# Streaming encoder layer on eight cores: paced weight casts, a first scan in two pieces, GELU ahead of the copies, residual additions on VectorE, and the second norm ahead of the pooling sums

## The edit

1. **Casts.** Of the 25 casts that POOL issued from `cast_weights(3)` on, 8 now come by the end of the first pooling (3 as before, 4 within it, 1 behind it), the others at single points of tile 0: two in its pooling gates, three and three among its additions, three at its output projection, six in its feed-forward.
2. **First scan.** `join_blocks` moves from DVE to POOL (ACT copies the PSUM slot to SBUF for it); in tile 0 the second `decay`, `turn_back` and `states_out` move behind products 1, 3 and 5 of the gates; the state-space rows and columns move from gates 4 to 7 of br 1 and 0, 1 of br 2 to gates 0 to 5 of br 2, and `glu` behind all of br 2. ACT makes ypT in tile 0.
3. **Norm.** PE adds the squares for the second norm of tile j-1 between the groups of `front(j)`, from the third on; ACT makes them there, and also copies the pooling inputs (`up_out`).
4. **Residuals** are added by DVE behind each scale, both "out" and "dn".
5. **Pooling of tile j+1**: only the first sum stays ahead of `make_h`; the differences go into turns 0 and 1 of `ffn(j)`, the product to turn 2, ypT to turn 3.
6. **GELU** of turn jq-1 comes ahead of the copies of turn jq on ACT, its gate ahead of the convolution of turn jq on DVE.

```diff
@@ pe_prog.front @@
                 if j and ot == 0:
                     st_step(mains[j - 1], 6)
                     st_step(mains[j - 1], 7)
+                    st_open(("n", "ffn", j - 1))
+                elif j and ot >= 2:
+                    st_step(mains[j - 1], ot - 2)
...
             for ot in range(4):
                 group(("pq", j, ot), t, 8, lambda kc: v1[:, kc, ot * 128:(ot + 1) * 128], lambda kc: hT[:, kc, :])
+                if j:
+                    st_step(mains[j - 1], ot + 2)
...
+            if j:
+                st_step(mains[j - 1], 6)
+                st_step(mains[j - 1], 7)
@@ pe_prog.back @@
-            gate_branch(t, 1, 4, wg, wb, 2, 1024, ypT, beside=lambda ot: s5_rows(t, ot - 4))
+            gate_branch(t, 1, 4, wg, wb, 2, 1024, ypT, beside=(lambda ot: s5_rows(t, ot - 4)) if j else None)
...
+                gate_branch(t, 2, 0, wg, wb, 2, 1024, ymT, beside=lambda ot: s5_rows(t, ot))
+                wl = weights("glu")
+                gate_branch(t, 2, 4, weights("gate21"), wb, 2, 1024, ymT, beside=lambda ot: s5_columns(t, ot - 4) if ot < 6 else None)
+                glu(t, wl)
@@ act_prog.front @@
+                if j and ot == 2:
+                    x2_square(mains[j - 1], 0)
...
+            for ot in range(4):
+                if j:
+                    x2_square(mains[j - 1], ot + 1)
+                if ot < 2:
+                    if j:
+                        up_out(t, ot)
+                    continue
                 ap, fr = full_wait(ac, ("pq", j, ot))
                 ac.copy(out=halves(qT[:, ot - 2, :], t), in_=ap[:, :, 0:hn]).then_inc(fr, 1)
+            if j:
+                for kc in range(5, 8):
+                    x2_square(mains[j - 1], kc)
@@ act_prog.ffn @@
                 u = NFF * j + jq
+                if jq:
+                    gelu(t, jq - 1)
                 ap, fr = full_wait(ac, ("a", j, jq))
...
-                if jq:
-                    gelu(t, jq - 1)
@@ dve_prog @@
+        def resid_add(t, which, ot):
+            n = t["n"]
+            x = xb_of(t)
+            u = tf_at[(which, t["j"], ot)]
+            v.wait_ge(s_rd, rd_count(which, t["j"]) - 7 + ot)
+            v.tensor_tensor(out=x[:, ot, 0:n], in0=x[:, ot, 0:n], in1=tf[:, u % 3, 0:n], op=ALU.add).then_inc(s_x2, 1)
...
                 product(t, 1, ot)
+
+                if j == 0 and ot == 1:
+                    for pt in scan_parts(t)[1:]:
+                        decay(t, pt)
+                if j == 0 and ot == 3:
+                    turn_back(t)
+                if j == 0 and ot == 5:
+                    states_out(t)
...
             for ot in range(8):
                 resid_scale(t, "out", ot)
+                if ot:
+                    resid_add(t, "out", ot - 1)
+            resid_add(t, "out", 7)
...
+                if jq:
+                    gate(jq - 1)
                 freed(v, ("a", j, jq))
...
-                if jq == 0 and j + 1 < NM:
+                if jq < 2 and j + 1 < NM:
+                    pool_inputs(mains[j + 1], jq)
+                if jq == 3 and j + 1 < NM:
                     yp_out(mains[j + 1])
@@ pool_prog @@
+        def join_blocks():
+            freed(po_, ("r", 0))
+            part = jsum.rearrange("p r (g k) -> p g r k", k=NPB)
+            S = Sst[:, 0]
+            step(po_.tensor_copy(out=S, in_=part[:, :, :, NPB - 1]))
+            for k in range(NPB - 2, -1, -1):
+                po_.tensor_tensor(out=ct1[:], in0=S, in1=A1k[:], op=ALU.mult).then_inc(s_pl, 1)
+                n_self[0] += 1
+                tt(ct2[:], S[:, :, ::-1], A2k[:], ALU.mult)
+                tt(ct1[:], ct1[:], part[:, :, :, k], ALU.add)
+                tt(S, ct1[:], ct2[:], ALU.add)
+            po_.memset(tick[:, 3:4], 0.0).then_inc(s_s0, 1)
...
-            if j:
-                add_resid(mains[j - 1], "dn")
+            if j == 0:
+                for ot in (2, 5):
+                    full_wait(po_, ("b", j, 1, ot))
+                    cast_weights(1)
...
-                if j == 0:
+                if j == 0 and ot % 3 == 0:
                     cast_weights(1)
...
-                if j == 0 and n_cast[0] < len(CAST_ORDER):
+                if j == 0 and ot % 3 == 0:
                     cast_weights(1)
...
-            add_resid(t, "out")
+            if j == 0:
+                for ot in (1, 5):
+                    full_wait(po_, ("out", j, ot))
+                    cast_weights(1)
+            if j == 0:
+                cast_weights(1)
             if j + 1 < NM:
                 pooling(mains[j + 1])
+            if j == 0:
+                for jq in (1, 4, 7, 10, 13, 16):
+                    full_wait(po_, ("a", j, jq))
+                    cast_weights(1)
...
         cast_weights(3)
+        join_blocks()
         first_pooling(mains[0])
-        cast_weights(6)
+        cast_weights(1)
```

231 lines of the change are left out of this document (124 added, 107 removed).

## The program it belongs to

```python
def layer(x, ...):                                   # x: frames x 1024; two groups: 2 x 8192 and 16 x 16 frames
    h = rmsnorm(x, g_pre1)
    z = h @ w_in                                     # 512 for the state space, 256 pooling, 256 queries
    y_ssm = gelu(s5_scan(z[:, :512]))                # 32 groups x 64 complex states, one scan along the frames
    y_ssm = y_ssm * sigmoid(y_ssm @ w_glu + b_glu)
    y_pool = pool_means_of_2_4_8_16(z[:, 512:768]) @ w_pool * pool_scale
    y_mem = attention(z[:, 768:], 256 memory tokens)
    gates = sigmoid(h @ w_gate + b_gate)             # 3 x 1024
    merged = sum over the three branches of gates_b * (y_b @ w_br_b)
    x = x + rmsnorm(merged @ w_out, g_post1)         # residual "out"
    h2 = rmsnorm(x, g_pre2)
    a, g = split(h2 @ w_ffn_up)                      # 2 x 2816
    f = (gelu(causal_conv3(a)) * g) @ w_ffn_down
    return x + rmsnorm(f, g_post2)                   # residual "dn"
```

## The kernel as it stood

| | |
|---|---|
| three runs | 1576.63, 1641.15, 1573.4 us |
| profiled execution | 1569.6 us, span of its slowest core (7) 1567.8 us |
| spans of the eight cores | 1559.4 to 1567.8 us |
| busy, core 7 | PE 1228.7 (78%), PEld 950.8, DVE 750.8 (48%), ACT 628.4 (40%), POOL 359.4 (23%) us |
| mean granted TensorE clock | 0.893 to 0.902 |

### One profiled run, no edit

One profiled execution on the slowest core, in us unless ns is written; L12 is line 12 of the kernel. 1 busy time (PEld: TensorE's weight loads), 2 busy tenths in 40 slices (PEclk: granted clock), 3 DMA queues, 4 the chain that ended last, 5 costly groups with the idle time before them and its releaser, 6 DMA issues.

```text
span 1567.8 us, 29292 instructions; the slowest of 8 cores (1559.4 to 1567.8 us)
## 1 busy us (share of the span) xinstructions
PE 1228.7 (78%) x10368; PEld 950.8 (61%) x10368; DVE 750.8 (48%) x1573; ACT 628.4 (40%) x1332; POOL 359.4 (23%) x425
## 2 busy tenths in 40 slices
PE   2889966639136789989986998799588989959993
PEld 0456733427125467767864786588367766837782
DVE  6766784472102545364355545722734364335522
ACT  3544432313013445533452543245366533354531
POOL 1668430421111400003440000232400003430003
PEclk9999987859667899999997999899799998979997
DMA  9766958279999923335331333253133234222331
GB/s 168 130 108 95 132 108 163 84 85 174 130 123 165 184 90 129 110 116 212 106 132 54 135 102 115 108 200 125 55 108 127 94 108 173 95 81 96 140 120 69
DMA packets 33582, 190.12 MB, mean 121 GB/s; under 512 B 9088, under 2 KB 9984, under 8 KB 19200
## 3 DMA queue, kind: packets, MB, share of 16 engines
q1 hardware_dynamic: 26288, 143.68, 27.3%
q0 software_dynamic: 7152, 44.57, 21.8%
HBM read 223.56 MB, written 39.65 MB: 168 GB/s over the span
## 4 chain that ended last, share of the span: by engine, by line
PE 56%; DVE 14%; issue 10%; ACT 7%; POOL 5%; another core or an unknown queue 4%; DMA 2%; DVEq 0%; ACTq 0%; POOLq 0%; SPq 0%
PE ps L538 43%; ACT s_arena L1292 2%; PE ps L581 2%; DVE s_arena L1893 2%; PE ps L572 2%; DVE s_arena L1885 2%; PE ps L831 2%; DMA s_arena<-wsrc 2%; POOL s_arena L2062 2%; DVE s_arena L1783 2%; PE ps L829 1%; PE ps L552 1%; PE ps L730 1%; ACT s_arena L1287 1%
## 5 line engine op out<-in xcount | busy, mean ns | idle before, releaser
L538 PE MATMUL ps<-s_arena,s_wA 128*128 128x260 bf16 (+1 forms) x6784 | 847.2, 283 | 198.0 <-DMA s_wB<-wbf 71.0
L538 PEld LDWEIGHTS ps<-s_arena,s_wA 128*128 128x128 bf16 x6784 | 666.3, 100 | 353.5 <-issue 235.0
L2062 POOL TENSOR_TENSOR s_arena<-s_arena 128x520 f32<-128x520 f32 (+1 forms) x64 | 103.1, 1642 | 743.1 <-DVE s_arena L1817 743.1
L1825 DVE SCALAR_TENSOR_TENSOR s_arena<-s_arena,ps 128x520 f32<-128x520 f32 (+1 forms) x96 | 66.9, 697 | 270.6 <-PE ps L538 136.1
L1173 ACT ACTIVATE s_arena<-ps,s_hbias 128x520 f32<-128x520 f32 (+1 forms) x96 | 66.8, 698 | 234.8 <-PE ps L538 234.7
L1893 DVE SCALAR_TENSOR_TENSOR s_arena<-s_arena,s_prm 128x520 f32<-128x520 f32 (+1 forms) x88 | 67.2, 764 | 182.2 <-ACT s_ahist L1297 182.2
L1817 DVE SCALAR_TENSOR_TENSOR s_arena<-s_arena,s_prm,s_rstd 128x520 f32<-128x520 f32 (+1 forms) x64 | 81.5, 1321 | 99.3 <-ACT s_rstd L1052 98.8
L1280 ACT COPY s_arena<-s_ahist 128x2 f32<-128x2 f32 x132 | 21.3, 192 | 211.0 <-PE ps L538 208.0
L1029 ACT ACTIVATE s_sq<-s_arena 128x520 bf16<-128x520 f32 (+1 forms) x128 | 78.9, 635 | 46.6 <-DMA s_arena<-xT 19.0
L1292 ACT ACTIVATE s_arena<-ps,s_prm 128x520 f32<-128x520 f32 (+1 forms) x132 | 81.5, 661 | 0.0
L572 PE MATMUL ps<-s_arena,s_wA 128*128 128x512 bf16 x192 | 49.3, 406 | 31.3 <-ACT s_arena L1337 30.8
(11 more groups left out here) (229 smaller groups left out, 1545.9 us busy)
## 6 DMA issues: line engine op xcount, KB each, us to landing
s_wA<-wbf SPq DMA_DIRECT2D x84, 1024.0 KB, 5.0
...
s_wB<-wbf SPq DMA_DIRECT2D x20, 512.0 KB, 7.0
s_arena<-xT SPq DMA_DIRECT2D x3, 2080.0 KB, 13.2
yT<-s_arena SPq DMA_DIRECT2D x3, 2080.0 KB, 7.0
...
```

The costliest lines, as they stand in the source:

```text
L538: ins = pe.matmul(ap[:, hf, 0:hn], lh, rh[:, hf * hn:(hf + 1) * hn], start=kc == 0, stop=kc == kcn - 1)
L1825: v.scalar_tensor_tensor(out=halves(dst, t), in0=halves(tA[:, ot % 4, :], t), scalar=1.0, in1=ap[:, :, 0:hn], op0=ALU.add, op1=ALU.mult).t ...
L2062: po_.tensor_tensor(out=x[:, ot, 0:n], in0=x[:, ot, 0:n], in1=tf[:, u % 3, 0:n], op=ALU.add).then_inc(s_x2, 1)
```

## Timing with the edit

Change in run time: -5.1%.

The changed kernel takes 1495.35 us (median of four runs) where the kernel before, run beside it, takes 1575.22: ratio 0.949 (95% interval 0.947 to 0.952). The forecast was 1502, in a range of 1468 to 1548. In the profiled execution, 1496.03 us, the slowest core spans 1494.5 us against 1567.8.

The account below looks back on a forecast made before the run. PE, the busiest engine, was held by waits for s_wB weights (71.0 us) and feed-forward gates (42.2). Terms −58 + 2 − 9 − 8 = −73 gave 1496.6, times 1.0045 1503, stated as 1502; range 1468 to 1548.

Parts of the forecast that it names:

- First gate: Start of tile 0's gates, after first scan, join and pooling: at 318 us instead of 341.6, 23.6 earlier.
- brs0: Weight load for tile 0's state-space branch: wanted at 383, landing near 400, stall about 17 us; branch start 42.4 earlier.
- The 23.6 of the scan: Tile 0: the gates' earlier start, counted within the 58 us gain as only moving the demand for brs0.
- Second stall: Tile 0, the 27.64 us wait for brs1: 4 left for it and 8 for out1 and in0, so −15.6.
- Ring of ACT and DVE: Feed-forward turns of copies, convolution and GELU: 3.77 us in tiles 1 and 3, 4.0 in tile 0, 4.93 in tile 2.
- The −5 a tile at the start: First feed-forward turns of tiles 0 to 2: pooling's differences moved and the wait for the first gate largely gone, −5 each.
- Norm: Changes of tile: six square waits cost 8.7 us against 9 to 11 gained behind the front; 0, −2 and 0.
- Clock: Front groups: pauses for squares can pull down PE's granted clock; 4 us added.
- Rival E: Fronts: the six pauses put every group at half rate, 18 groups at 1.8 more, +32, 1535 us; chance .14.
- D: Feed-forward: slower handovers between ACT and DVE make all 88 turns 5.2 us, +101, in all 1599 us; chance .03.
- C: Tile 0: later demand or faster loads leave almost no stall, 28 us less, 1474 us; chance .15.
- Rival B: Tile 0: casts and loads still alternate packets, so brs0 lands at about 432 and the stall stays; 1549 us, chance .12.

Follow-up runs that it names:

- e10: The changed kernel with all pooling sums and differences of DVE again ahead of h of the feed-forward; ratio 0.953 to the kernel before.
- e3: The changed kernel with GELU behind the copies on ACT and the gate behind the convolution on DVE, as before; ratio 0.968 to the kernel before.
- e2: The changed kernel with the old casts: six behind the first pooling, one ahead of each of 16 additions; ratio 0.976 to the kernel before.
- e1: The kernel before with only the cast positions of the change; ratio 0.980 to the kernel before.
- e5: The changed kernel with the residual additions given back to POOL, as before; ratio 0.955 to the kernel before.

## Looking back

### Why the prediction was right, and where its steps were not

- **First gate.** 312 on core 0, 309.6 on core 7, forecast 318. The join took 17.4 us, as costed; the missed piece is its start: I tied it to h (266.7), while it waits only for ACT's copy, at 261.2.
- **brs0.** Wanted at 372 to 378 (forecast 383), there at 397.6 to 400.1 (forecast 400), wait 22 to 27 (forecast 17). The demand came earlier by at least as much as the first gate. The landing was forecast by a slip: nine and a half casts from 285 on, at 10.3 to 11 us each, end at 383 to 390 and not at the 392 to 396 that the text gives. The trace has ten casts from 279.7 on, the last one issued at 374.2 and landed 18.3 us later, at 392.5 (core 0). The method held, the close hit is in part luck.
- **The bracket "The 23.6 of the scan is within this: it only moves the demand for brs0" was wrong.** With the casts alone PE takes up brs0 at 415 (mean of the undisturbed cores) and not at 400, and some 17 of the 52 us are the scan's. The sum was right because it was made for both parts together; splitting it, I would have given the casts all of it, where they have 34.
- **Second stall.** No wait for brs1 and 14 for in0 on most cores, where I had 4 and 8. A wait for in0 beyond 10 us was one of the signs that would show the forecast wrong; the missing 4 of brs1 paid for most of it. Tile 0 gave 57.6 on core 7, from whose rows the 58 was made, and 52.4 on the mean of cores: core 7 had been among the latest for brs0.
- **Ring of ACT and DVE.** In tiles 1, 0, 2 and 3 a turn takes 3.82, 4.05, 4.87 and 3.84 us against 3.77, 4.0, 4.93 and 3.77: the sum of the parts holds to 0.07. The terms made from it were less good. The −5 a tile at the start were −4.2, −2.5 and −2.9 in tiles 0 to 2 (first four turns, mean of the cores), and they come from the GELU order (e10, e3), not from pooling's move as I had written. Another 3 us in each of these tiles (1.4 in tile 3) came between the last copy and the down projection, which no term of mine held. The longer turn of tile 2 cost 8.9 and not 12, since only the 17 later turns have it. So tile 2 lost 3.4 and not 7.
- **Norm.** The size was right (−1.5 and +0.4, forecast −2 and 0) by luck, the reasons for it were not. The pauses are six of 1.37 to 1.55 us, about as costed (8.7). Against them I had set "some 9 to 11 gained behind the front"; the steps between groups gain the 2.8 us of the shorter tail. The rest of the gain comes from DVE and POOL, and the steps in a row would have been 6 us faster at each change. I had set the 10.18 against the place of the steps without asking what DVE did meanwhile.
- **Clock.** The +4 did not come: groups after pauses of 1.37 take 1.96 us. The gates of tiles 1 to 3 need 231.7 us in both, but that mean lies between 229 and 235 in the other runs and could hide 3 us. Rival E is excluded for this change by the groups, D by the turns (3.8 to 4.9), and C by the wait of 22.
- **Rival B** is in e2 and not in the change: with 14 casts around it, x takes 91 us and brs0 122; with the cast queue empty 13 and 15. The Trainium skill's rule (DMA: Bandwidth & Descriptors, Queues, rings and completion order: the queues of an engine are served in turn, a packet each) agrees with these two, and with the change itself: its cast queue was never empty from 279.7 to 392.5 (core 0), and x, issued at 337, landed at 397. In e1 (core 0), whose casts leave a gap between 372.0 and 377.1, x took 21 us. So a load is helped by a cast queue that is empty when it comes. Whether fewer casts or wider gaps bring that about was not separated by a run.
- **Residuals.** −3.6 and −2.7 against −4 and −4; e5 gives both back.
- **Sum and range.** −71.0 against −73 in mean span. Tile 0 gave 5.6 less than forecast, and the clock term, which did not come, made up 4 of these: part of the closeness is chance. The forecast's own ends, 1484 to 1535, do not follow from the three terms named for them, which give 1496 to 1539; the stated range held either way.

The median came 7 us lower than the forecast, of which 6 are the factor of 1.0045 from profile to median: here the profiled execution and the median agree within 0.1%.
